# One-hot rows by wide operations, and the expert operand normalised inside the projection's loop

### What does this kernel compute?

```python
x = x + _mem_attend(_rmsnorm(x, norm_xattn), mem_k, mem_v, w_mq, w_mo)
x = x + _peer(_rmsnorm(x, norm_ffn), w_pq, sub_keys, u_experts, v_experts)
...
def block(xb):      # in _peer: 128 tokens
    qh = jnp.einsum('td,de->te', xb, w_pq).reshape(PEER_BLOCK, PEER_HEADS, 2, PEER_HALF)
    s = jnp.einsum('thcd,hckd->thck', qh, sub_keys).astype(jnp.float32)
    sv, si = lax.top_k(s, PEER_TOPK)
    cand = (sv[:, :, 0, :, None] + sv[:, :, 1, None, :]).reshape(PEER_BLOCK, PEER_HEADS, -1)
    cid = (si[:, :, 0, :, None] * N_KEYS + si[:, :, 1, None, :]).reshape(PEER_BLOCK, PEER_HEADS, -1)
    top_s, top_pos = lax.top_k(cand, PEER_TOPK)
    eid = jnp.take_along_axis(cid, top_pos, axis=-1)
    gate = jax.nn.softmax(top_s, axis=-1)
    ue = u_experts[eid]
    act = jax.nn.gelu(jnp.einsum('thkd,td->thk', ue, xb).astype(jnp.float32), approximate=False)
    coef = (gate * act).astype(xb.dtype)
    ve = v_experts[eid]
    return jnp.einsum('thk,thkd->td', coef, ve)
```

### What was edited?

The one-hot rows: in place of eight operations of 128 columns for a quad (compare with a scalar, multiply by a scalar), one comparison of 512 columns against a broadcast, then two multiplications of 512 columns with broadcast gates, behind a wait on the comparison. The columns' comparison moves between them.

The expert operand: the first 12 of its 16 tiles are normalised one after each projection unit, into a new buffer; the last four behind the loop. ScalarE starts to round them once all 16 are there, and VectorE alone makes all lower parts, where GpSimd made every second one.

```diff
@@ -853,7 +853,8 @@
     scale_ready = sem("scale_ready")
     rescaled = sem("rescaled")
     renormed_hi = sem("renormed_hi")
-    renormed_lo = [sem("renormed_lo0"), sem("renormed_lo1")]
+    renormed_lo = sem("renormed_lo")
+    early = region(WR + 8 * TPAD, W_SIZE - NR_SIZE - 8 * TPAD)("early", [KT - 4, T])
 
     def residual_and_projection(run, base, gain, split=None, first_head=None, renormalise=False):
 
@@ -865,9 +866,8 @@
         LAST = KT // 2 - 1
         column = lambda k: vecs[:, gain + k:gain + k + 1]
 
-        def lower_renormed(eng, how, k):
-            eng.wait_ge(renormed_hi, k + 1)
-            how.tensor_tensor(xlo[:, k], scaled[:, k % 4], xhi[:, k].bitcast(F32), ALU.subtract).then_inc(renormed_lo[k % 2], 1)
+        def normal(k):
+            return early[:, k] if k < KT - 4 else scaled[:, k - (KT - 4)]
 
         with nc.Block() as block:
             @block.sync
@@ -947,12 +947,13 @@
                 project(LAST, 1)
                 if renormalise:
                     for k in range(KT):
-                        act.wait_ge(rescaled, k + 1)
+                        if k == 0:
+                            act.wait_ge(rescaled, KT)
                         if k < KT - 1:
                             act.wait_ge(operand_passed, 2 * (KT - 1) + k + 1)
                         else:
                             finished(act, base2 + KT)
-                        nc.scalar.copy(xhi[:, k], scaled[:, k % 4]).then_inc(renormed_hi, 1)
+                        nc.scalar.copy(xhi[:, k], normal(k)).then_inc(renormed_hi, 1)
 
             @block.vector
             def _(dve):
@@ -997,21 +998,24 @@
                 scale_out(0, 0)
                 ahead(base2, 0, 1)
                 scale_out(0, 1)
+                def rescale(out, k):
+                    nc.vector.scalar_tensor_tensor(out, row(x, k), vecs[:, bass.ds(k + gain, 1)], rinv[:], ALU.mult, ALU.mult).then_inc(rescaled, 1)
+
                 with dve.Fori(1, LAST) as i:
                     for s in (0, 1):
                         ahead(base2, i, s)
                         scale_out(i, s)
+                        if renormalise:
+                            rescale(row(early, 2 * i + (s - 2)), 2 * i + (s - 2))
                 ahead(base2, LAST, 0)
                 scale_out(LAST, 0)
                 ahead(base2, LAST, 1)
                 if renormalise:
-                    for k in range(KT + 2):
-                        if k < KT:
-                            if k >= 4:
-                                dve.wait_ge(renormed_lo[k % 2], (k - 4) // 2 + 1)
-                            nc.vector.scalar_tensor_tensor(scaled[:, k % 4], x[:, k], column(k), rinv[:], ALU.mult, ALU.mult).then_inc(rescaled, 1)
-                        if k >= 2 and k % 2 == 0:
-                            lower_renormed(dve, nc.vector, k - 2)
+                    for k in range(KT - 4, KT):
+                        rescale(normal(k), k)
+                    for k in range(KT):
+                        dve.wait_ge(renormed_hi, k + 1)
+                        nc.vector.tensor_tensor(xlo[:, k], normal(k), xhi[:, k].bitcast(F32), ALU.subtract).then_inc(renormed_lo, 1)
                 scale_out(LAST, 1)
 
             @block.tensor
@@ -1055,9 +1059,6 @@
                 with pool.Fori(0, KT // 2) as i:
                     for s in (0, 1):
                         sum_squares(pool, 2 * i + s, s, T, before)
-                if renormalise:
-                    for k in range(1, KT, 2):
-                        lower_renormed(pool, nc.gpsimd, k)
 
     first_head, attend = attention(nc, sem, region, a, dict(WR=WR, AFTER=8 * TPAD, W_SIZE=W_SIZE, pu=pu, pm=pm, q_s=q_s, xhi=xhi, xlo=xlo, ident=ident))
     residual_and_projection(0, OUT0, V_XATTN, split=Split(), first_head=first_head)
@@ -1100,6 +1101,7 @@
     hot_r = place("hot_r", [2, 4, 2, P], F32R)
     hot_c = place("hot_c", [2, 4, P], F32R)
     lower_sums = place("lower_sums", [2, 4, NGRP, GRP])
+    found = place("found", [2, 4, P], F32R)
     place = region(XR, HR - XR)
     table = [place(f"table{i}", [NGRP, TC, GRP]) for i in (0, 1)]
     iota = consts[:, C_IOTA:C_IOTA + P]
@@ -1120,6 +1122,7 @@
     slots_taken = primed["slots_taken"]
     route_chain = sem("route_chain")
     rows_hot = sem("rows_hot")
+    rows_found = sem("rows_found")
     cols_hot = sem("cols_hot")
     lower_out = sem("lower_out")
     x_parked = sem("x_parked")
@@ -1258,14 +1261,17 @@
             nc.vector.tensor_tensor(table[s][:, :, 4 * k:4 * k + 4, :].rearrange("p g t i -> p t g i"),
                                     sums[:, :, 0], lower_sums[:, k % 2], ALU.add).then_inc(table_filled, 1)
 
+        def wide(t, k):
+            return t[:, bass.ds(c * TC + 4 * k, 4)].unsqueeze(2).broadcast_to([P, 4, P])
+
+        steps = iota.unsqueeze(1).broadcast_to([P, 4, P])
         for k in range(QUADS):
-            for i in range(4):
-                at = bass.ds(c * TC + (4 * k + i), 1)
-                for side, gates in enumerate((gate_hi, gate_lo)):
-                    ins = nc.vector.tensor_scalar(hot_r[:, k % 2, i, side], iota, rowT[:, at], gates[:, at].bitcast(F32), ALU.is_equal, ALU.mult)
+            nc.vector.tensor_tensor(found[:, k % 2], steps, wide(rowT, k), ALU.is_equal).then_inc(rows_found, 1)
+            nc.vector.tensor_tensor(hot_c[:, k % 2], steps, wide(colT, k), ALU.is_equal).then_inc(cols_hot, 1)
+            dve.wait_ge(rows_found, c * QUADS + (k + 1))
+            for side, gates in enumerate((gate_hi, gate_lo)):
+                ins = nc.vector.tensor_tensor(hot_r[:, k % 2, :, side], found[:, k % 2].bitcast(F32), wide(gates.bitcast(F32), k), ALU.mult)
             ins.then_inc(rows_hot, 1)
-            nc.vector.tensor_tensor(hot_c[:, k % 2], iota.unsqueeze(1).broadcast_to([P, 4, P]),
-                                    colT[:, bass.ds(c * TC + 4 * k, 4)].unsqueeze(2).broadcast_to([P, 4, P]), ALU.is_equal).then_inc(cols_hot, 1)
             if k:
                 fill(k - 1)
         fill(QUADS - 1)
```

### What did one profiled run look like?

One profiled execution on the slowest core, in us unless ns is written; L12 is line 12 of the kernel. 1 busy time (PEld: TensorE's weight loads), 2 busy tenths in 40 slices (PEclk: granted clock), 3 DMA queues, 4 the chain that ended last, 5 costly groups with the idle time before them and its releaser, 6 DMA issues. The chain is left out here.

```text
span 5287.5 us, 94599 instructions
## 1 busy us (share of the span) xinstructions
PE 5052.9 (96%) x39028; PEld 4965.2 (94%) x39028; DVE 2478.2 (47%) x4167; ACT 1315.5 (25%) x1447; POOL 1360.4 (26%) x619
## 2 busy tenths in 40 slices
PE   7899988889999998999999999999999999999997
PEld 7699988889978998999999999999999999999997
DVE  4423435553222327577677777710444444444443
ACT  4432334432122212222211111122222222222222
POOL 0400003321000003334333333333433323332332
PEclk9999998999998999999999999999999999999998
DMA  5422330022333234333343443444333333333332
GB/s 214 152 100 78 115 113 24 24 90 88 121 133 109 85 115 150 108 126 110 108 141 129 134 140 129 148 145 152 143 138 120 138 138 138 121 138 138 138 121 81
DMA packets 222710, 638.37 MB, mean 121 GB/s; under 512 B 12416, under 2 KB 117248, under 8 KB 166528
## 3 DMA queue, kind: packets, MB, share of 16 engines
q1 hardware_dynamic: 222592, 636.92, 33.8%
HBM read 532.87 MB, written 104.01 MB: 120 GB/s over the span
## 5 line engine op out<-in xcount | busy, mean ns | idle before, releaser
L227 PE MATMUL pu<-xhi,whi 128*128 128x272 f32 x7456 | 1556.5, 290 | 46.6 <-PEq L872 20.1
L227 PE MATMUL pu<-xhi,wlo 128*128 128x272 f32 x7456 | 1553.3, 290 | 0.0
L227 PE MATMUL pu<-xlo,whi 128*128 128x272 f32 x7456 | 1548.5, 290 | 0.0
L227 PEld LDWEIGHTS pu<-xhi,whi 128*128 128x128 f32 x7456 | 1183.4, 190 | 51.8 <-issue 40.6
L227 PEld LDWEIGHTS pu<-xlo,whi 128*128 128x128 f32 x7456 | 1183.3, 190 | 0.0
L227 PEld LDWEIGHTS pu<-xhi,wlo 128*128 128x128 f32 x7456 | 1174.8, 191 | 0.0
L211 ACT CAST whi<-raw 128x2048 fp32r<-128x2048 f32 x393 | 748.8, 1905 | 1513.9 <-PE pm L227 1184.6
L216 DVE TENSOR_TENSOR wlo<-raw,whi 128x2048 fp32r<-128x2048 f32 x265 | 609.6, 2300 | 587.6 <-ACT whi L211 587.5
L216 POOL TENSOR_TENSOR wlo<-raw,whi 128x2048 fp32r<-128x2048 f32 x128 | 599.7, 4685 | 1082.1 <-ACT whi L211 1082.1
L1401 POOL TENSOR_TENSOR clo<-coef,chi 128x544 fp32r<-128x544 f32 x124 | 261.3, 2127 | 995.7 <-ACT chi L1405 995.7
L1462 DVE TENSOR_TENSOR x<-pm,x 128x544 f32<-128x544 f32 x256 | 185.6, 725 | 584.0 <-PE pm L227 584.0
(11 more groups left out here) (276 smaller groups left out, 5150.9 us busy)
## 6 DMA issues: line engine op xcount, KB each, us to landing
raw<-units SPq DMA_DIRECT2D x393, 1024.0 KB, 4.8
h_s<-h_out SPq DMA_DIRECT2D x128, 272.0 KB, 2.1
gate_s<-table SPq DMA_DIRECT2D x17, 2048.0 KB, 9.5
h_in<-h_s SPq DMA_DIRECT2D x32, 1088.0 KB, 7.2
gate_in<-gate_s SPq DMA_DIRECT2D x32, 1088.0 KB, 9.2
q_s<-q_out SPq DMA_DIRECT2D x32, 320.0 KB, 2.2
qh<-q_s SPq DMA_DIRECT2D x8, 1088.0 KB, 7.4
qkv_s<-convd SPq DMA_DIRECT2D x24, 320.0 KB, 2.2
```

Of the source, the lines that this page charges most:

```text
L227: ins = nc.tensor.matmul(out, w, xs[b][m == 1], start=(first and n == 0 and m == 0), stop=(last and n == len(terms) - 1 and m == 2))
```

### How fast was the old version?

| | us |
|---|---|
| time, median of 3 | 5281.91 |
| the profiled execution's own time | 5289.48 |
| its span | 5287.5 |
| TensorE / VectorE / ScalarE / GpSimd busy | 5052.9 / 2478.2 / 1315.5 / 1360.4 |
| 130 us just before the table (2400 to 2530) | TensorE busy 130.00, 1044 matmuls, granted clock 1.00 |
| table stretch (2535.0 to 3469.5) | 934.50; TensorE busy 897.18, granted clock 0.98 |
| one-hot rows, 544 operations with the upper and 544 with the lower gates | median 0.341 each, longest 4.718 |
| the two copies of the sums, a quad | 0.690 and 0.692 |
| first product of the expert operand starts / TensorE stops / starts again | 1998.2 / 2006.0 / 2026.1 |
| ScalarE's copies of that operand, back to back | three in 2.05 |

### Did it help?

Change in run time: -1.2%.

The kernel after takes 5225.47 us (median of 4, 5217.85 to 5229.79) against 5287.19 us before on the same chip: a ratio of 0.9883, with a 95% interval from 0.987 to 0.9896. That is about 62 us less. The profiled execution's span fell from 5287.5 to 5227.8 us.

A forecast was written before the change was run, and what follows sets the result against it. TensorE, busy for 96% of the span, was taken to set the end almost everywhere, so only its waits for VectorE could shrink. 5281.9 - 44 (table stretch) - 9.5 (expert operand) = 5228 us, range 5216 to 5249.

The forecast's parts named there:

- the mechanism it gave for the larger part: Table stretch: wide operations, read as not held by GpSimd, shorten TensorE's waits at chunk boundaries; gain 44 us.
- the expert operand: End of projection: 12 of 16 products made earlier in VectorE's waits, output at 2013.3 instead of 2022.9; 9.5 us saved.
- a wide operation was read as not held by GpSimd: Table stretch: a wide tensor-tensor operation took 0.68 us in all 136 cases, so GpSimd was taken not to hold it.
- at a boundary VectorE still loses 2.3 us of issue: Chunk boundaries of the table: the 2.3 us loss stays, making the quad about 0.6 us late, perhaps 1 to 2.
- how much was to be had: Table stretch: 934.5 us against 878 at TensorE's pace, so 56 us available; 5 to 20 left, 44 taken.
- the rival: Table stretch: gate multiplications at 1.64 us each, held 1.1 us a quad, give about 5360 us; slower, chance 0.03.

### Why was the prediction right, and where two of its steps were wrong?

It forecast 5228 us (5216 to 5249), faster with a chance of 0.95, and 5225.47 us was measured, against 5287.19 before. Its total held, but the mechanism it gave for the larger part did not, and that the total held all the same was luck: two errors cancelled.

**The main cause.** VectorE's loop over the gate table used to jump back to code that, by the loads on the instruction queue, had to be fetched again. It issued nothing for 2.3 to 2.6 us at each of 7 jumps, and this put the last one-hot row operation of the next quad (four tokens) behind the start of GpSimd's 4.5 us weight split, which held it to its end. TensorE then waited 4.8 to 5.1 us and ran at half clock (0.50 granted, which is 1.2 of 2.4 GHz) for another 3.2 to 6.0 us. The change's shorter loop body has no such gap. This made 49 of the 62 us; the shorter stop for the expert operand made 10. With the narrow operations kept and the loop written out straight, the eight waits fell from 39.7 us to one of 5.3 us, the stretch in which the table of gates is built from 933.5 to 884.6 us (884.5 with the whole change), and the kernel from 5290.27 to 5236.28 us. With the wide operations kept but four chunks in a pass of the loop, three gaps of 2.3 us came back and the kernel took 5242.17 us, 17 more than with two. With the gaps kept and GpSimd's split cut in four, so that one hold is shorter, the seven waits fell to 1.65 to 2.75 us. The Trainium skill has this rule under "Runtime: NRT & Kernel Launch", section "Instruction fetch mechanics": a taken branch whose target is outside the current window forces a fetch before execution goes on. The traces agree: the instruction queue made 38 loads in this stretch before and 2 after, one of the 38 started 0.4 us into each gap, and the straight version made 12 and had no gap. The page's block of 16 KiB isn't what this queue shows: 59 loads brought 0.48 MB over the span, 8 KB each.

**Wrong: a wide operation was read as not held by GpSimd.** The reading came from the columns' comparison, which took 0.68 us in all 136 cases. But that one always came right behind the narrow operations, and if a split was under way they had already waited it out: none of the 136 started under one. In the kernel after, the wide comparison of the rows stands first, and it lasted 2.8 to 3.4 us in 50 of 136 cases, all of them started under a split and ended 0.55 us behind it; with one multiplication of 4.99 us, 123 us were lost, against 147 us for the narrow ones before. The page "SBUF — State Buffer" of the Trainium skill, section "Who interferes with whom", says that a VectorE instruction with two SBUF inputs contends with a GpSimd instruction that reads SBUF, and that the second to start blocks until the first is done. These traces agree: in the four-chunk loop the product that started 0.07 us behind a split took 4.99 us.

The trace of the kernel before held the answer already, in the routing's product of 2048 elements, laid beside GpSimd's split:

```profile
2083.13 5.84 POOL L216 TENSOR_TENSOR wlo<-raw,whi 128x2048 fp32r<-128x2048 f32 x1 [7.31 <-ACT whi L211]
...
2084.55 6.57 DVE L1216 TENSOR_TENSOR cand<-cand,f 128x2048 f32<-128x2048 f32 x1
```

All ten of these wide products ran beside a split and ended 2.15 us behind its end. With the split cut in quarters, one that no part of it overlapped took 2.29 us.

**Wrong: "at a boundary VectorE still loses 2.3 us of issue".** The gap was taken as fixed, though it hung on the length of the loop's code, which the change cut: after, there are no gaps. The two errors went opposite ways. With the hold judged rightly and the gap kept, most of the waits would have been forecast to stay: the four-chunk loop shows two of 4.65 us at three jumps.

**Right: how much was to be had.** At TensorE's full pace the table's stretch was put at 878 us, from unit and quad durations, so 56 us could be won, made of waits and of clock. It now takes 884.5 us. What remains is the first wait of 5.4 us, where the routing has only just ended, and the slow clock behind it. The forecast took 44 us of the 56, and 49 came: 34 of waits and 15 of clock.

**Right: the expert operand.** A gain of 9.5 us was forecast from 12 of 16 normalised tiles made early in VectorE's idle time. TensorE's stop fell from 20.1 to 9.9 us. VectorE's output was forecast to end 7.3 us behind TensorE's stop (2013.3 against 2006.0) and ended 6.7 us behind it. ScalarE's copies began later, at 2003.45, and ran at 0.56 us each rather than the 0.67 assumed. With this part alone the kernel took 5274.49 us against 5290.27.

**Right to reject the rival, but its price was wrong.** The gate multiplications were given 1.64 us each should they run like the routing's product, and 1.1 us a quad of hold on top; their median is 0.682 us. The 6.57 us behind the 1.64 already had a hold in it, so the rival counted the hold twice. Its sum doesn't come out either: 7.2 us x 8 quads x 17 chunks = 979 us for the stretch, 45 more than the 934.5 before, and with the 9.5 us off for the operand about 5317 us, not 5360.

### What carries over to other kernels?

An engine that is idle for a quarter of a stretch (VectorE: 689.8 of 934.5 us busy) can still stop the bottleneck at one place in it: look at what its idle time just before the wait is put down to, and read "issue" at a loop's jump as a cost of the code's length, which unrolling (straight code) or a shorter body removes. Whether one engine holds another's instruction can't be read from an instruction that always follows one already held; compare only those that have occasion to start under it, and before a slow row is taken for its operation's pace, lay it beside the other engine's timeline. A wait of TensorE costs more than itself when the clock is low behind it: 15 of the 49 us here.

### What did the runs show that was not expected?

- VectorE's gap appears at a jump back of a long loop body (2.3 to 2.6 us, narrow rows in two chunks, or wide rows in four), not with wide rows in two chunks, and not in straight code of 17 chunks.
- A tensor-tensor operation with both inputs in SBUF is held by GpSimd's tensor-tensor like a narrow two-scalar one: 2.8 to 3.4 us instead of 0.68. The sums' copies, which read PSUM, took 0.69 us each time, also in the 67 of 136 quads, after, in which they started under a split. The routing's product of 2048 elements took 6.57 us beside a split and 2.29 without one.
- Order of start decides: 0.03 to 0.05 us behind a split's start a product ran its 0.68 us in all 29 cases (both wide kernels), and the split took 5.2 us instead of 4.5 to 4.6; 0.07 to 0.08 us behind one, it took 4.99 us in both cases.
- Shorter waits cost clock more rarely: in the 6 us behind seven waits of 4.8 to 5.1 us the granted clock was 0.50 to 0.53 or 0.72 to 0.73 every time; behind seven of 1.65 to 2.75 us it was 0.72 three times and 1.00 four times.
